# Six instead of four groups of block products in the first column pair of an FFN output projection

**Profile.** One profiled execution on the slowest core, in us unless ns is written; L12 is line 12 of the kernel. 1 busy time (PEld: TensorE's weight loads), 2 busy tenths in 40 slices (PEclk: granted clock), 3 DMA queues, 4 the chain that ended last, 5 costly groups with the idle time before them and its releaser, 6 DMA issues.

```text
span 1754.0 us, 25247 instructions
## 1 busy us (share of the span) xinstructions
PE 1743.8 (99%) x8882; PEld 1470.2 (84%) x8882; DVE 1235.7 (70%) x1747; ACT 969.2 (55%) x1316; POOL 159.7 (9%) x236
## 2 busy tenths in 40 slices
PE   9999999999999999999999999999999999999998
PEld 7888888888888788888888888888888888888786
DVE  6555565655457877676667787777777887797976
ACT  7555565665446665554556574444444444465664
POOL 3000101111100110001110101111111000000002
PEclk9999999999999999999999999999999999999999
DMA  8478977969896677789996769999999965678796
GB/s 296 153 239 219 247 230 185 253 188 259 235 292 239 208 249 228 239 271 302 251 249 212 265 229 298 288 276 287 277 281 281 268 196 189 204 236 295 259 320 220
DMA packets 237130, 434.73 MB, mean 248 GB/s; under 512 B 20439, under 2 KB 46983, under 8 KB 235655
## 3 DMA queue, kind: packets, MB, share of 16 engines
q1 hardware_dynamic: 206134, 346.80, 59.0%
q0 software_dynamic: 29376, 75.50, 21.6%
q10 hardware_dynamic: 1552, 11.54, 1.6%
HBM read 429.61 MB, written 79.69 MB: 290 GB/s over the span
## 4 chain that ended last, share of the span: by engine, by line
PE 95%; DVE 3%; ACT 1%; DMA 1%; issue 0%; SPq 0%; DVEq 0%; ACTq 0%
PE bank L1362 18%; PE bank L738 10%; PE bank L740 10%; PE bank L739 10%; PE bank L1364 9%; PE bank L1070 7%; PE bank L1072 7%; PE bank L1071 7%; PE bank L1166 3%; PE bank L1266 3%; PE bank L1267 2%; PE bank L1167 2%; PE bank L952 2%; DVE wlo L2126 2%; PE bank L763 1%; PE bank L953 1%
## 5 line engine op out<-in xcount | busy, mean ns | idle before, releaser
L2126 DVE TENSOR_TENSOR wlo<-raw,whi 128x1024 fp32r<-128x1024 f32 (+1 forms) x658 | 807.2, 1231 | 451.3 <-ACT whi L1539 257.9
L1539 ACT ACTIVATE whi<-raw 128x1024 fp32r<-128x1024 f32 x296 | 313.1, 1060 | 348.7 <-PE bank L1364 204.9
L1362 PE MATMUL bank<-actA,whi 128*128 128x512 f32 x1344 | 472.0, 394 | 0.0
L1364 PE MATMUL bank<-actA,wlo 128*128 128x256 f32 x1344 | 380.1, 283 | 0.0
L1362 PEld LDWEIGHTS bank<-actA,whi 128*128 128x128 f32 x1344 | 252.4, 188 | 58.3
L1499 ACT ACTIVATE whi<-raw 128x1024 fp32r<-128x1024 f32 x202 | 214.0, 1061 | 155.5 <-PE bank L1072 142.5
L1364 PEld LDWEIGHTS bank<-actA,wlo 128*128 128x128 f32 x1344 | 252.7, 188 | 0.0
L1525 ACT ACTIVATE whi<-raw 128x1024 fp32r<-128x1024 f32 (+1 forms) x159 | 166.5, 1050 | 133.9 <-PE bank L740 51.2
L738 PE MATMUL bank<-whi,actA 128*128 128x512 f32 x460 | 187.5, 408 | 0.0
L740 PE MATMUL bank<-whi,actA 128*128 128x512 f32 x460 | 181.5, 395 | 0.0
L739 PE MATMUL bank<-wlo,actA 128*128 128x512 f32 x460 | 181.4, 394 | 0.0
(11 more groups left out here) (412 smaller groups left out, 2694.3 us busy)
## 6 DMA issues: line engine op xcount, KB each, us to landing
raw<-in_w_ffn_in SPq DMA_DIRECT2D x88, 1024.0 KB
raw<-in_w_in SPq DMA_DIRECT2D x46, 1024.0 KB
raw<-in_w_ffn_out SPq DMA_DIRECT2D x74, 512.0 KB, 5.2
raw<-weight_sums SPq DMA_DIRECT2D x72, 512.0 KB, 5.7
weight_sums<-in_w_ffn_out POOLq DMA_DIRECT2D x20, 1024.0 KB, 11.6
weight_sums<-weight_sums POOLq DMA_DIRECT2D x36, 512.0 KB, 17.8
raw<-in_w_attn_br SPq DMA_DIRECT2D x16, 1024.0 KB
raw<-in_w_mem_kv SPq DMA_DIRECT2D x16, 1024.0 KB
```

Of the source, the lines that this page charges most:

```text
L1362: pe.matmul(dst[:, :], whi[:, s, o:o + P], actA[:, :, kt, :], start=(kt == 0), stop=False)
L1364: mm = pe.matmul(dst[:, 0:S], wlo[:, s, o:o + P], actA[:, 0, kt, :], start=False, stop=(kt == KD - 1))
L1539: act.activation(whi[:, ks % AHEAD, 0:w], raw[:, c, ks % 2, 0:w], ACT.Copy).then_inc(hi_done, 1)
L2126: dve.tensor_tensor(wlo[:, vs % AHEAD, 0:w], raw[:, c, vs % 2, 0:w], f32(whi[:, vs % AHEAD, 0:w]), ALU.subtract).then_inc(lo_done, 1)
```

**Old kernel.**

| what | value |
| --- | --- |
| time, median of 3 runs | 1756.32 us (1755.6 to 1756.78) |
| profiled execution, its own time | 1755.75 us |
| its span | 1754.0 us |
| TensorE (PE) busy | 1743.8 us, 99% |
| VectorE (DVE) busy | 1235.7 us, 70% |
| ScalarE (ACT) busy | 969.2 us, 55% |
| DMA, mean over the span | 248 GB/s |
| chain that ended last, by engine | PE 95%, DVE 3%, ACT 1%, DMA 1% |

**Reference program.**

```python
SEQ, D_MODEL, D_FF = 256, 2048, 5632

def conv_gated_ffn(h, w_ffn_in, conv_w, conv_b, w_ffn_out):
    S = h.shape[1]
    a = h @ w_ffn_in
    ap = jnp.pad(a, ((0, 0), (CONV_WIDTH - 1, 0), (0, 0)))
    c = conv_b
    for k in range(CONV_WIDTH):
        c = c + ap[:, k:k + S] * conv_w[k]
    gate, up = c[..., :D_FF], c[..., D_FF:]
    return (jax.nn.gelu(gate, approximate=True) * up) @ w_ffn_out
...
        h = rmsnorm(x, g_ffn_pre[l])
        x = x + rmsnorm(conv_gated_ffn(h, w_ffn_in[l], conv_w[l], conv_b[l], w_ffn_out[l]),
                        g_ffn_post[l])
```

**Patch.** The first pair gets six groups, as the second has. Its 56 units (28 block products, 28 plain) become 62 (42 and 20), with seven leading plain units and then the pattern of the second pair. All three batches of token sums are made in the first pair, from units 7, 15 and 23 on; before, two were made there (from units 9 and 17) and the third in the second pair. Two more groups of weights are summed during the FFN input: the steps of these sums start at unit 6 of it and come every 7 units, not at unit 8 and every 8.

```diff
-    G0, G1 = 4, 6
+    G0, G1 = 6, 6
...
-    PAIR0 = pair_units(0, G0, "s" * 9 + "FsFFsFFsFsFFsFsFFsFs" + "FFs" * 8 + "sss")
+    PAIR0 = pair_units(0, G0, "s" * 7 + "FFFsFFFFs" * 5 + "F" * 7 + "sss")
     PAIR1 = pair_units(1, G1, "F" + "s" + "FFFsFFFFs" * 5 + "FFFs" + "FFF" + "s" * 8)
...
-    BATCH_AT = lambda b: 9 + 8 * b if b < 2 else START[1] + 2
+    BATCH_AT = lambda b: 7 + 8 * b
...
-        weight_sum_steps(V_FIN + 8, 8, 2 * LATE_SUMS + 2, O_SUMS, LATE_SUMS, 8)
+        weight_sum_steps(V_FIN + 6, 8, 2 * LATE_SUMS + 2, O_SUMS, LATE_SUMS, 7)
```

**After the run.** The edit hardly moved the run time (+0.27%).

The changed kernel takes 1760.72 us (median, 1760.4 to 1762.71), the kernel before, run beside it, 1755.99 us (1755.43 to 1756.78): a ratio of 1.0027, interval 1.0018 to 1.0036, so 4.7 us slower. The profiled execution has a span of 1759.2 us, where it had 1754.0 us.

What follows compares the result with a forecast made beforehand. TensorE was taken to bound the FFN output. From 1756.3 us, 2.8 us of removed matmuls were subtracted and 9 us of TensorE stall added: 1762.5 us, predicted as 1762 us, range 1754.5 to 1767.5 us.

Steps and rivals of the forecast that it cites:

- the gain: In the FFN output's first pair, 504 matmuls become 492; 12 times 0.23 us removes 2.8 us from the path.
- the stall: TensorE should stall about 9 us between units 7 and 30 of the first pair, none of which comes back.
- VectorE's lag: First pair, units 7 to 30: 56 us of VectorE work against 40 us of matmuls, so VectorE falls 16 us behind.
- The total of idle time: VectorE's 20.6 us idle in the first pair just fits the added 7.3 and 9.5 us, but not at their place.
- The second pair: Taking the third batch out of the second pair returns next to nothing, since TensorE hardly waited there.
- Transfers: Denser weight sums load DMA further in the FFN input, where it moved 278 GB/s; nothing was counted for it.
- The way to the other side: Slots, plain units between and instruction overlap soak up VectorE's lag; only the 2.8 us remain, giving 1753.5 us.

**Why the prediction was right.**

The kernel became 4.7 us slower (1760.72 against 1755.99 us) because VectorE could not follow: in the first column pair of the FFN output the new order puts more of the short block products, each with half the matmuls of a plain unit (6 instead of 12) but the same low word of its weights (the remainder that VectorE makes of each unit) to make, beside three batches of token sums. TensorE then waited sixteen times for a low word, between 1552 and 1592 us, and lost some 8.5 us by it. With all token sums left out and everything else of the change kept, the kernel took 1752.32 us, so they cost 8.4 us there and the change without them would have gained 3.5 us. The prediction of 1762 us, slower, with a range from 1754.5 to 1767.5 us, held, and so did its reason. Both of its terms came out near: the gain was 0.8 us larger than forecast and the stall 0.6 us smaller, so that the kernel lost 4.7 us where the sum had 6.2 us.

- **The gain.** Predicted were 12 matmuls of 0.23 us, 2.8 us. Without token sums the kernel ran 1755.87 - 1752.32 = 3.5 us faster than before. The 0.8 us above the 2.8 us are of the size of the waits that the kernel before had for low words, 1.2 us in all, 0.9 us of them in the second pair, beside its third batch. The traces bear this out in part: without token sums the first pair is 2.9 us shorter than before, and the second, up to its last five units, 0.6 us.
- **VectorE's lag.** Predicted were 56 us of VectorE work from the first pair's unit 7 to its unit 30 against 40 us of matmuls, a lag of 16 us; overlap of neighbouring instructions and some 3 us hidden by the four slots of weights would leave a stall of 9 us. The stall was 8.4 us. The prediction gave no size for the overlap; its 9 us leave 4 us for it. The trace has the size: behind one another, a low word takes 1.14 us and a sum 0.60 us from start to start, not their durations of 1.22 and 0.68 us. 24 x 1.14 + 39 x 0.60 (the 30 sums and nine low words of sums) is 50.8 us, so the overlap takes off 5.1 us. Less 40 us, a lag of 11 us is left, of which 2 to 3 us were hidden, as the difference to the stall; that the slots hid them is argued, from TensorE's first wait coming only at 1552 us. The Trainium skill's page "VectorE: DVE Perf Modes" (section "The TRN2 errata — SBUF-src ops pay a fixed extra latency per instruction") gives (N + 151)/0.96 ns for a float32 `tensor_tensor` add, measured there as 691 ns at N = 512; an estimate by the same formula for N = 1024 is 1224 ns. The trace's durations of 682 and 1220 ns agree. A sum over instructions needs the spacing, which in this trace is some 0.08 us shorter.
- **Which part costs.** The prediction counted the third batch and the denser order together. Without the third batch the changed kernel took 1757.5 us, so that batch costs 3.2 us and the first two, in the new order, 5.2 us. The kernel before with nothing but the new order and its two batches two units earlier took 1760.63 us, 4.8 us over its own time. How much of this is the order and how much the earlier start of the batches is open. So the order with that start is enough to lose about as much as the whole change did; the third batch eats what the two further groups save.
- **The total of idle time says nothing about it.** VectorE had 20.6 us idle in the first pair before, and 9.5 + 7.3 us were added. They would have fitted in all, but the prediction held that they would not at their place, and so it was. In the changed kernel VectorE is busy 10.00 of every 10 us from 1544 to 1594 us and then idles again before the low words of the end of the pair, 7.7 us from 1597 to 1632 us.
- **The second pair.** Predicted was next to nothing from moving the third batch out. The changed kernel is 5.7 us behind the kernel before at the end of the first pair and 5.1 us near the end of the second, a return of 0.6 us.
- **Transfers.** The prediction counted nothing for the denser weight sums, and rightly. In the FFN input TensorE issued 1141 matmuls in 200 us before and after, with 278 and 292 GB/s, and the FFN output began at 1514.4 and 1514.5 us.
- **The way to the other side** was that the lag is soaked up and 1753.5 us remain. It did not come about: the first token sum starts at 1538.6 us, TensorE's first wait for a low word ends at 1552.7 us, and from there on the waits return every few microseconds until 1591.2 us.

**What to carry to other kernels.**

When a product is replaced by one with fewer matmuls, check what each unit costs on the engines that prepare it: here a block product takes TensorE 6 x 0.23 = 1.4 us and VectorE 1.14 us, so it leaves 0.25 us for anything else, where a plain unit leaves 1.65 us. Side work such as token sums belongs beside the long units. What the lag exceeds the prefetch by is lost, 8.4 us here, and the 7.7 us that VectorE idled later did not win it back. To forecast such a place, sum the spacing of instructions, from start to start, over the stretch where the two meet, and not busy time over the whole stage.

**What the runs showed of the hardware that was not expected.**

VectorE's instructions overlap here where one does not wait for the one in front: a float32 `tensor_tensor` of 128x1024 is listed with 1.22 us but the next starts after 1.14 us, and one of 128x512 with 0.68 us after 0.60 us. In these lines of the changed kernel's timeline (start us, us) the second sum reads what the first wrote:

```profile
1577.09 0.69 DVE L2393 TENSOR_TENSOR y<-xs_full,gT 128x512 f32<-128x512 f32 x1
1577.69 1.22 DVE L2126 TENSOR_TENSOR wlo<-raw,whi 128x1024 fp32r<-128x1024 f32 x1
1578.83 0.69 DVE L2396 TENSOR_TENSOR y<-y,gT 128x512 f32<-128x512 f32 x1
1579.43 1.22 DVE L2126 TENSOR_TENSOR wlo<-raw,whi 128x1024 fp32r<-128x1024 f32 x1
```

So a low word put between the two links of such a chain costs no more than its own 1.14 us. Where a link follows directly on the one whose result it reads, and so has to wait for it, nothing overlaps, as in these lines of the kernel before (timeline of VectorE), 0.72 us from start to start:

```profile
1323.53 0.68 DVE L2775 TENSOR_TENSOR asum<-bank,asum 128x512 f32<-128x512 f32 x1
1324.25 0.69 DVE L2777 TENSOR_TENSOR asum<-asum,rtok 128x512 f32<-128x512 f32 x1
```

That the first of these two reads a bank is not the reason: two sums that read banks and do not wait for each other (L2869 at 1636.51 us and L2872 at 1637.12 us, kernel before) start 0.61 us apart.

TensorE started slowly after each of its sixteen waits for a low word. The first matmul behind a wait of 1.30 us is listed with 0.51 us, and the next follows after 0.34 us instead of 0.23 us (changed kernel, timeline of TensorE):

```profile
1574.89 0.51 PE L1070 MATMUL bank<-whi,gT 128*128 128x512 f32 x1 [1.30 <-DVE wlo L2126]
1575.23 0.39 PE L1071 MATMUL bank<-wlo,gT 128*128 128x512 f32 x1
1575.47 0.39 PE L1072 MATMUL bank<-whi,gT 128*128 128x512 f32 x1
```

The step behind the first matmul is 0.33 to 0.35 us in all sixteen, about 0.1 us more than usual, so some 1.7 us of the 8.5 us lost lie behind the gaps and not in them. The granted clock stayed at 1.00, its higher level of 2.4 GHz, through the whole stretch of these waits, 1552 to 1592 us.
